# A fused trunk layer on eight cores: another order for the cycle of one head's scan

**Profile.** One profiled execution on the slowest core, in us unless ns is written; L12 is line 12 of the kernel. 1 busy time (PEld: TensorE's weight loads), 2 busy tenths in 40 slices (PEclk: granted clock), 3 DMA queues, 4 the chain that ended last, 5 costly groups with the idle time before them and its releaser, 6 DMA issues.

```text
span 685.7 us, 11983 instructions; the slowest of 8 cores (680.3 to 685.7 us)
## 1 busy us (share of the span) xinstructions
PE 600.7 (88%) x3851; PEld 334.4 (49%) x3911; DVE 302.5 (44%) x538; ACT 251.6 (37%) x406; POOL 143.2 (21%) x219
## 2 busy tenths in 40 slices
PE   0584997896768878999999999999999999999994
PEld 0242454563435644555564444555555555444473
DVE  1395837469495826544446752222222222112343
ACT  2465575766844261322236751111111111112111
POOL 1010215817466330000024500000000000121210
PEclk9896999999989998999999999999999999999998
DMA  8999977563676831994550645666663321000313
GB/s 182 226 206 169 170 116 108 97 147 52 140 107 143 206 135 25 230 204 81 81 101 4 105 62 90 102 103 101 103 104 60 58 43 29 1 0 5 120 50 135
DMA packets 18075, 72.01 MB, mean 105 GB/s; under 512 B 2400, under 2 KB 7648, under 8 KB 13024
## 3 DMA queue, kind: packets, MB, share of 16 engines
q0 software_dynamic: 7440, 44.70, 42.0%
q1 hardware_dynamic: 10576, 26.55, 12.5%
HBM read 108.07 MB, written 7.86 MB: 169 GB/s over the span
## 4 chain that ended last, share of the span: by engine, by line
PE 76%; DMA 10%; DVE 5%; issue 5%; ACT 2%; POOL 1%; DVEq 0%; POOLq 0%; ACTq 0%; SPq 0%
PE ps L483 44%; PE ps L701 12%; DMA first<-w_ada 8%; PE ps L677 5%; PE ps L686 4%; PE ps L544 3%; DMA xT<-x 2%; PE ps L652 1%; PE ps L552 1%; DVE xT L1125 1%; DVE ntmp L977 1%; PE ps L497 1%; PE ps L579 1%; POOL sbf L1194 1%; PE ps L606 0%
## 5 line engine op out<-in xcount | busy, mean ns | idle before, releaser
L483 PE MATMUL ps<-hT,ring 128*128 128x512 bf16 (+1 forms) x1691 | 318.8, 345 | 11.4 <-DMA ring<-w_head 4.3
L483 PEld LDWEIGHTS ps<-hT,ring 128*128 128x128 bf16 x1728 | 168.3, 98 | 151.4 <-issue 14.9
L1117 DVE TENSOR_TENSOR actT<-ps,silt 128x512 bf16<-128x512 f32 (+1 forms) x66 | 39.8, 602 | 141.3 <-PE ps L483 140.4
L882 ACT ACTIVATE silt<-ps 128x512 f32<-128x512 f32 (+1 forms) x66 | 34.6, 525 | 144.9 <-PE ps L483 144.9
L701 PE MATMUL ps<-actT,fow 128*128 128x512 bf16 (+1 forms) x390 | 71.9, 343 | 0.3
L1109 DVE SCALAR_TENSOR_TENSOR xT<-ps,modT,xT 128x512 f32<-128x512 f32 (+1 forms) x48 | 31.3, 660 | 75.2 <-PE ps L701 65.7
L739 ACT ACTIVATE sqb<-xT 128x512 bf16<-128x512 f32 (+1 forms) x48 | 26.7, 558 | 94.5 <-DVE xT L1109 91.7
L701 PEld LDWEIGHTS ps<-actT,fow 128*128 128x128 bf16 x396 | 38.8, 98 | 32.7
L497 PE MATMUL ps<-scT,first 128*128 128x2 bf16 x384 | 11.9, 165 | 30.6 <-DMA first<-w_ada 30.6
L1134 POOL DMA_DIRECT2D ring<-wffin x11 | 5.9, 536 | 142.9 <-PE ps L483 130.4
L686 PE MATMUL ps<-mergedT,ring 128*128 128x512 bf16 (+1 forms) x189 | 35.3, 343 | 0.2
(11 more groups left out here) (142 smaller groups left out, 726.0 us busy)
## 6 DMA issues: line engine op xcount, KB each, us to landing
first<-w_ada POOLq DMA_DIRECT2D x12, 1024.0 KB, 13.8
ring<-wffin POOLq DMA_DIRECT2D x11, 1024.0 KB, 9.2
xT<-x SPq DMA_DIRECT2D x8, 1024.0 KB, 10.2
ring<-w_mrg POOLq DMA_DIRECT2D x8, 768.0 KB, 11.8
fow<-wffout POOLq DMA_DIRECT2D x6, 704.0 KB, 13.3
y<-xT SPq DMA_DIRECT2D x8, 512.0 KB, 3.5
ring<-w_head POOLq DMA_DIRECT2D x4, 768.0 KB, 15.6
st<-Xb SPq DMA_DIRECT2D x8, 320.0 KB, 6.1
```

The costliest lines, as they stand in the source:

```text
L483: ins = pe.matmul(pt[:, 0:n], w[:, kc, :], hT[:, kc, t0:t0 + n], start=kc == 0, stop=kc == KC - 1)
L882: act.activation(silt[:, N[it] % 2, 0:n], ps_of(of, 0)[:, 0:n], AF.Silu, bias=0.0, scale=1.0).then_inc(a_ff, 1)
L1117: dve.tensor_tensor(actT[:, j, t0:t0 + n], ps_of(of, 1)[:, 0:n], silt[:, N[it] % 2, 0:n], ALU.mult).then_inc(v_act, 1)
```

**Old kernel.**

- median of 3 runs: 686.21 us (685.98 to 686.85)
- the profiled execution: 687.34 us; span of its slowest core 685.7 us
- TensorE busy, slowest core: 600.7 us (88%)
- VectorE, ScalarE, GpSimd busy: 302.5, 251.6, 143.2 us
- TensorE busy from 0 to 80 us: 42.1 of 80 us
- TensorE busy from 100 to 260 us: 128.5 of 160 us
- TensorE busy from 360 to 680 us: 313.6 of 320 us
- chain that ended last: TensorE 76%, DMA 10%, VectorE 5%, issue 5%

**Computes.**

```python
def trunk_layer(x, mod, s0_fwd, s0_bwd, grid, lb, norm1_g, w_in, hgrn_norm_g, w_branch_a,
                pool_w, pool_scale, w_branch_b, w_out, norm2_g, w_ffn_in, w_ffn_out):
    shift1, scale1, gate1, shift2, scale2, gate2 = [m[:, None, :] for m in jnp.split(mod, 6, axis=-1)]
    h = rmsnorm(x, norm1_g) * (1.0 + scale1) + shift1
    zq, zf_fwd, zf_bwd, zi, zog, zpool, zga, zgb = jnp.split(h @ w_in, SPLITS, axis=-1)
    o_a, S_f, S_b = hgrn2_branch(zq, zf_fwd, zf_bwd, zi, zog, lb, hgrn_norm_g, s0_fwd, s0_bwd)
    pm = pool_minus_self_2d(zpool) if grid else pool_minus_self_1d(zpool)
    o_b = jnp.einsum('btgc,gcd->btgd', pm.reshape(B, T, N_POOL_GROUPS, POOL_GROUP), pool_w)
    o_b = o_b.reshape(B, T, D_B) * pool_scale
    merged = jax.nn.sigmoid(zga) * (o_a @ w_branch_a) + jax.nn.sigmoid(zgb) * (o_b @ w_branch_b)
    x = x + gate1 * (merged @ w_out)
    h2 = rmsnorm(x, norm2_g) * (1.0 + scale2) + shift2
    g_part, u_part = jnp.split(h2 @ w_ffn_in, 2, axis=-1)
    return x + gate2 * ((jax.nn.silu(g_part) * u_part) @ w_ffn_out), S_f, S_b
```

**Modification.** The list is put in another order. In a cycle, `po` of head hh now stands ahead of the second `kq` of head hh + 1; its `nm` and `on` move into the next cycle, behind the scores; `gs` of both directions stands straight behind the scores, and `u`/`st` and the `ex` of the second direction behind it. `zog` 1 moves ahead of the first cycle, and the other filling and the `ada` blocks are placed anew. At the start `rm` 2 moves ahead of `xn` 2, the bias copy `hb` moves from VectorE to ScalarE, and the bias of the queries becomes an item of its own (`eq`). The first `mb` items wait for their own token group in place of all three. Some items at the start of the FFN change places.

```diff
@@ -114,39 +114,46 @@
 
     order += [("ada", 2), ("rms", 0, 0), ("ada", 3), ("gm", 0), ("rs", 0), ("pf", 0, 0), ("pq", 0, 0), ("xn", 0)]
     order += [("rms", 0, 1), ("gm", 1), ("rs", 1), ("pf", 0, 1), ("pq", 0, 1), ("rm", 0), ("rms", 0, 2), ("gm", 2), ("rs", 2), ("xn", 1)]
-    order += [("rm", 1), ("pf", 0, 2), ("pq", 0, 2), ("xn", 2), ("ada", 0), ("ada", 1), ("hb",), ("ev", 0), ("mod", 0, 0)]
-    order += [("rm", 2), ("ev", 1), ("gl", 0), ("mod", 0, 1)]
+    order += [("rm", 1), ("pf", 0, 2), ("pq", 0, 2), ("rm", 2), ("xn", 2), ("ada", 0), ("ada", 1), ("hb",), ("ev", 0), ("mod", 0, 0)]
+    order += [("ev", 1), ("gl", 0), ("eq", 0), ("eq", 1), ("mod", 0, 1)]
     v = [("v", i) for i in range(NT)]
     order += v[0:4] + [("gs", 0, 0)] + v[4:8] + [("mod", 0, 2), ("ex", 0, 0)] + v[8:]
-    order += [("gs", 0, 1), ("kq", 0, 0), ("ex", 0, 1), ("kq", 0, 1), ("zog", 0)]
+    order += [("gs", 0, 1), ("ex", 0, 1), ("kq", 0, 0), ("zog", 0), ("zog", 1), ("kq", 0, 1)]
     zp = [("zp", i) for i in range(NT)]
     p1 = [[("p1", g, tg) for tg in range(3)] for g in range(4)]
     p2 = [[("p2", g, tg) for tg in range(3)] for g in range(4)]
-    late = [[[("zog", 1)], [("zog", 2)], zp[0:1], zp[1:2]], [[("zog", 3)], zp[2:4], zp[4:5], []], [zp[5:6], zp[6:7], zp[7:8], zp[8:9]]]
+    fill = [[[("zog", 2)], [("zog", 3)], zp[0:1]], [zp[1:3], zp[3:4], zp[4:6]], [zp[6:7], zp[7:8], zp[8:9]]]
     for hh in range(3):
         nx = hh + 1
-        on = [[("on", hh - 1, tg)] if hh >= 1 else [] for tg in range(3)]
-        order += [("tr", hh, 0, 0), ("tr", hh, 0, 1)] + on[0]
-        for tg in ((0, 1, 2) if hh == 0 else (2,)):
-            order += [("pg", nx, tg, 0), ("sg", nx, tg, 0), ("pg", nx, tg, 1), ("sg", nx, tg, 1)]
-        order += [("gl", nx)] + ([("ada", 4)] if hh == 0 else [])
-        order += [("sc", hh, 0, 0), ("sc", hh, 1, 0), ("pq", nx, 0), ("sc", hh, 2, 0), ("tr", hh, 1, 0)] + late[hh][0] + [("tr", hh, 1, 1)]
-        order += [("sc", hh, 0, 1), ("pq", nx, 1), ("sc", hh, 1, 1), ("sc", hh, 2, 1), ("gs", nx, 0), ("pq", nx, 2), ("ada", 5 + 2 * hh)]
-        order += [("u", hh, 0, 0), ("u", hh, 0, 1), ("st", hh, 0), ("ex", nx, 0)] + late[hh][1]
-        order += [("gs", nx, 1), ("u", hh, 1, 0), ("u", hh, 1, 1), ("st", hh, 1)] + on[1]
-        order += late[hh][2] + [("ex", nx, 1)] + late[hh][3]
-        order += [("u", hh, 2, 0), ("u", hh, 2, 1), ("st", hh, 2)] + on[2] + [("kq", nx, 0)]
-        order += [(kind, nx + 1, 0, dr) for dr in range(2) for kind in ("pg", "sg")] if hh < 2 else []
-        order += [("ada", 6 + 2 * hh), ("kq", nx, 1), ("end", hh)] + [("po", hh, tg) for tg in range(3)]
-        order += [("nm", hh, 0), ("nm", hh, 1), ("pg", nx + 1, 1, 0) if hh < 2 else zp[9], ("nm", hh, 2)]
-        order += [("sg", nx + 1, 1, 0), ("pg", nx + 1, 1, 1), ("sg", nx + 1, 1, 1)] if hh < 2 else []
+        gate = [[("pg", nx, tg, dr), ("sg", nx, tg, dr)] for tg in ((0, 1, 2) if hh == 0 else (1, 2)) for dr in range(2)]
+        if hh == 0:
+            order += gate[0] + [("tr", 0, 0, 0), ("tr", 0, 0, 1)] + gate[1]
+            gate = gate[2:]
+        else:
+            order += [("tr", hh, 0, 0), ("tr", hh, 0, 1)]
+        order += gate[0] + [("sc", hh, 0, 0), ("sc", hh, 1, 0)] + gate[1] + [("sc", hh, 2, 0)] + gate[2] + [("tr", hh, 1, 0)]
+        order += gate[3] + [("gl", nx), ("tr", hh, 1, 1), ("sc", hh, 0, 1), ("sc", hh, 1, 1), ("sc", hh, 2, 1)]
+        if hh == 0:
+            order += [("pq", nx, 0), ("gs", nx, 0), ("pq", nx, 1), ("pq", nx, 2), ("ada", 4), ("gs", nx, 1)] + fill[0][0]
+            order += [("u", hh, 0, 0), ("u", hh, 0, 1), ("st", hh, 0)] + fill[0][1] + [("ex", nx, 0), ("ex", nx, 1), ("ada", 5)]
+        else:
+            order += [("nm", hh - 1, 0), ("nm", hh - 1, 1), ("pq", nx, 0), ("gs", nx, 0), ("pq", nx, 1), ("nm", hh - 1, 2), ("pq", nx, 2)]
+            order += [("ex", nx, 0), ("gs", nx, 1)] + fill[hh][0] + [("ada", 5 + 2 * hh)]
+            order += [("u", hh, 0, 0), ("u", hh, 0, 1), ("st", hh, 0), ("ex", nx, 1), ("on", hh - 1, 0)]
+        order += [("u", hh, 1, 0), ("u", hh, 1, 1), ("st", hh, 1)] + (fill[hh][1] + [("on", hh - 1, 1), ("on", hh - 1, 2)] if hh >= 1 else [])
+        order += [("u", hh, 2, 0), ("u", hh, 2, 1), ("st", hh, 2)] + fill[hh][2] + [("kq", nx, 0)]
+        order += [("pg", nx + 1, 0, 0), ("sg", nx + 1, 0, 0), ("pg", nx + 1, 0, 1)] if hh < 2 else []
+        order += [("po", hh, tg) for tg in range(3)] + [("kq", nx, 1)]
+        order += [("sg", nx + 1, 0, 1)] if hh < 2 else []
+        order += [("ada", 6 + 2 * hh), ("end", hh)]
+    order += [("nm", 2, 0), ("nm", 2, 1), zp[9], ("nm", 2, 2)]
     order += [("mg", 0, 0), ("tr", 3, 0, 0), ("tr", 3, 0, 1), ("on", 2, 0), ("mg", 0, 1), ("sc", 3, 0, 0), ("sc", 3, 1, 0)]
     order += [("mg", 0, 2), ("sc", 3, 2, 0), ("tr", 3, 1, 0), ("ada", 11), p1[0][0], ("tr", 3, 1, 1), ("sc", 3, 0, 1)] + p1[0][1:3]
     order += [("sc", 3, 1, 1), ("sc", 3, 2, 1), ("pm", 0), ("u", 3, 0, 0), ("u", 3, 0, 1), ("st", 3, 0), ("on", 2, 1)] + p2[0] + p1[1]
     order += [("u", 3, 1, 0), ("u", 3, 1, 1), ("pm", 1), ("st", 3, 1), ("on", 2, 2), ("mg", 1, 0), ("u", 3, 2, 0), ("u", 3, 2, 1)]
     order += [("st", 3, 2)] + p2[1] + [("mg", 1, 1), ("end", 3)]
-    order += [("po", 3, tg) for tg in range(3)] + p1[2] + [("pm", 2), ("mg", 1, 2)] + p2[2] + [("nm", 3, 0), ("nm", 3, 1), ("nm", 3, 2)]
-    order += p1[3] + [("on", 3, 0), ("pm", 3), ("on", 3, 1), ("on", 3, 2)] + p2[3]
+    order += [("po", 3, tg) for tg in range(3)] + p1[2] + [("pm", 2), ("mg", 1, 2)] + p2[2] + [("nm", 3, 0), ("nm", 3, 1)]
+    order += p1[3][0:2] + [("nm", 3, 2), p1[3][2], ("on", 3, 0), ("on", 3, 1), ("pm", 3), ("on", 3, 2)] + p2[3]
     for n_ in range(8):
         for tg in (range(3) if n_ < 7 else MID):
             if n_ >= 2:
...
@@ -162,8 +169,8 @@
         order += [wo[1][3 + q], mk[0][q]]
     order += [mk[0][3], wo[1][6], ("ra", 1, 1), mk[0][4], wo[1][7], mk[0][5]]
     order += [("ff", 0, 2), mk[0][6], mk[0][7], ("ff", 1, 2), ("rb", 1, 1), ("fs", 0, 2), mk[1][0], mk[1][1], ("fe", 0, 2), ("fs", 1, 2)]
-    order += [("ff", 0, 0), mk[1][2], mk[1][3], ("fe", 1, 2), ("fs", 0, 0), ("ff", 1, 0), mk[1][4], mk[1][5], ("fe", 0, 0), ("fs", 1, 0)]
-    order += [("ff", 2, 2), mk[1][6], mk[1][7], ("fe", 1, 0), ("fs", 2, 2), ("ff", 2, 0), ("fe", 2, 2), ("fs", 2, 0), ("fe", 2, 0)]
+    order += [("ff", 2, 2), mk[1][2], mk[1][3], ("fe", 1, 2), ("fs", 2, 2), ("ff", 0, 0), mk[1][4], mk[1][5], ("fe", 2, 2), ("fs", 0, 0)]
+    order += [("ff", 1, 0), mk[1][6], mk[1][7], ("fe", 0, 0), ("fs", 1, 0), ("ff", 2, 0), ("fe", 1, 0), ("fs", 2, 0), ("fe", 2, 0)]
     order += [(kind, j, 1) for j in range(3) for kind in ("ff", "fs", "fe")]
     order += [(kind, j, tg) for j in range(3, FC) for tg in range(3) for kind in ("ff", "fs", "fe")]
     for tg in range(3):
...
@@ -179,7 +186,7 @@
-PSUM_POOL = lambda it: "g" if (it[0] == "zog" and it[1] >= 1) or (it[0] == "ada" and it[1] >= 4) or (it[0] == "mg" and it[1] < 2) else "s" if it[0] in ("rms", "hb", "ada") else "f" if it[0] in ("pf", "pq") and it[1] == 0 else POOL_OF.get(it[0], "all")
+PSUM_POOL = lambda it: "g" if (it[0] == "zog" and it[1] >= 2) or (it[0] == "ada" and it[1] >= 4) or (it[0] == "mg" and it[1] < 2) else "s" if it[0] in ("rms", "hb", "ada") else "f" if it[0] in ("pf", "pq") and it[1] == 0 else POOL_OF.get(it[0], "all")
...
@@ -392,7 +399,7 @@
-                "ada": ((v_mod, n),), "v": ((a_v, n),), "rms": ((a_rs, 2 * n - 1),), "hb": ((v_hb, 1),), "rb": ((a_rs, 6 + 2 * n - 1),),
+                "ada": ((v_mod, n),), "v": ((a_v, n),), "rms": ((a_rs, 2 * n - 1),), "hb": ((a_hb, 1),), "rb": ((a_rs, 6 + 2 * n - 1),),
...
@@ -668,8 +675,8 @@
                 elif kind == "mb":
                     _, n_, tg = it
                     t0, n, g = TGS[tg]
-                    pe.wait_ge(v_oa, 12)
-                    pe.wait_ge(a_ob, N[("p2", 3, 2)])
+                    pe.wait_ge(v_oa, N[("on", 3, tg)])
+                    pe.wait_ge(a_ob, N[("p2", 3, tg)])
                     for sub, src in ((0, oaT), (1, obT)):
                         pt = bank_for(it, sub)
                         w = wtile(k, 2 * KC * 128 + 512 * sub, (4, 128))
...
@@ -774,14 +781,22 @@
                         act.wait_ge(t_full, full(it, tg))
                         act.activation(oaT[:, hh, t0:t0 + n], ps_of(it, tg)[:, 0:n], AF.Silu, bias=0.0,
                                        scale=1.0).then_inc(a_zog, 1)
+                elif kind == "hb":
+                    act.wait_ge(t_full, full(it, 0))
+                    act.copy(hb[:].rearrange("p j g -> p (j g)"), ps_of(it, 0)[:, 0:6]).then_inc(a_hb, 1)
                 elif kind == "ev":
                     g = it[1]
                     c = slice(1024 * g, 1024 + 256 * g)
                     act.wait_ge(v_rm, 6 + 3 * g)
-                    act.wait_ge(v_hb, 1)
+                    act.wait_ge(a_hb, 1)
                     for dr in range(2):
```

(9 more changed lines are left out.)

**Outcome.** Slower: a run takes 0.98% more time than it did.

| | before | after |
|---|---|---|
| median device time | 686.24 us (685.98 to 686.85) | 693.96 us (692.95 without the disturbed execution; 692.53 to 694.96) |
| ratio after to before | | 1.0098, 95% interval 1.0070 to 1.0127 |
| profiled execution, and its slowest core's span | 687.34, 685.7 us | 692.95, 691.4 us |
| TensorE busy, slowest core | 600.7 us (88%) | 610.9 us (88%) |
| TensorE busy from 100 to 260 us | 128.5 of 160 us | 129.1 of 160 us |

A forecast was written before the change was run, and what follows sets the result against it. TensorE was taken to bound the kernel, though not full from 100 to 260 us. Terms 5 + 3.4 + 1 + 1 + 1 + 3 made 14 us, counted as 11 after new waits: 675 us, range 665 to 684.

The forecast's parts named there:

- Some turns into new waits: In the cycles: part of the 14 us gained returns as new waits, above all for states behind both scans; 11 us counted.
- The way to the other side: Recurrence behind both scans delays updates, state copies, output products some 4 us in three cycles, loads collide; near 691 us; slower 0.10.
- Norm and squares: TensorE's waits for output squares and norms, 100 to 260 us: moved behind the next scores, about 5 of 6.6 us go.
- The 3.4 us for the projection's bank: TensorE's wait for a projection's bank, 100 to 260 us: all goes, its eviction no longer behind the exponentials' wait.
- Modulation loads: TensorE's waits for modulation weights, 100 to 260 us: 3 of 10.8 us go, much of the first cycle's wait stays.
- Updates: TensorE's waits for PSUM banks held by the state recurrence, 100 to 260 us: little change, 1 of 9.4 us goes.
- Fewer table changes on ScalarE: ScalarE changes tables less often, since log, norm and exponentials come together; no size of its own.
- Start, merge and FFN: Start saves about 1 us by bias copy and earlier bank reading, merge about 1 of 2.1 us, FFN almost nothing.

**Why the prediction was wrong.**

The prediction said 675 us, 11 us faster, from waits of TensorE that the new order would hide. The kernel took 693.96 us beside 686.24, so it was 19 us off and on the wrong side.

**The main cause.** In the new order VectorE starts the next head's keys and queries straight behind the last state update, while GpSimd is still writing the scaled state copies that the output products need. The last copies of the second and third cycle took 3.1 us each in place of 0.44; the output products waited 7.8 to 10.6 us for copies on every core, where they had waited 0.4 to 1.1. With one wait added, so that VectorE holds the keys until the copies are written, the ratio to the kernel before fell from 1.0098 to 1.0008 (687.11 us): 6.2 us less than the changed kernel, and the same as before. The output products then waited 1.5 to 2.4 us, and the second and third cycle together fell from 86.7 to 76.1 us (mean of the cores). Part of that is clock: the output products of these two cycles ran at a granted clock of 0.50 to 0.67 in the changed kernel and took 3.3 to 4.2 us, and at 1.00 with the keys held, 2.3 us. In the third cycle they had run low on seven of eight cores before the change too (0.55 to 0.66).

**The step that failed** is "Some turns into new waits, for the states behind both scans above all, so I count 11 us": what the new order would bring in new waits, put at 3 us of the 14 gained. The wait for the state copies alone came to 9.2 us (mean of the cores; 0.6 before). The prediction had its place nearly right, its cause wrong and its size too small. It summed what leaves TensorE's list of waits and priced VectorE's instructions one by one, but not what they meet on GpSimd. The profile of the kernel before had the clue: on core 1 the same ten state outputs that take 6 us now took 9.5 us there, beside the queries and the other direction's keys and queries, where nothing waited.

**The way to the other side.** It was named as 691 us, by updates, copies and output products 4 us later behind both scans, with the loads colliding too. The number is near, the mechanism is not: with the second direction's scan put back behind the first updates the kernel took 697.68 us (ratio 1.0164), 4.5 us more than the changed one. The place of that scan is a gain.

**Norm and squares, 5 us of 6.6.** These waits, 5.4 us on the mean of the cores, went from TensorE's list altogether. In their place came waits for the masking of scores that the kernel before did not have, 2.0 us ahead of scores and 0.8 ahead of the sums of squares (means of the cores), which the prediction put at nothing. The 3.4 us for the projection's bank went as predicted. Neither showed in the time of its cycle: the stretch from the first value projection to the end of the first cycle went from 73.1 to 75.9 us, with a wait of 3.6 to 5.9 us on every core for a modulation load, where none had been longer than 1.1 us.

**Modulation loads, 3 us off 10.8.** The 10.8 us was the longest of the eight cores. Their mean was 7.5 us and rose to 9.1 (5.4 to 7.5 us in the three kernels with the old cycles, 9.1 to 9.6 in the three with the new cycles and the loads as they are), and the longest wait moved into the first cycle, where the prediction had expected one to stay. So this term had the wrong sign. It mattered little for the time: with the first block used earlier these waits fell to 3.5 us, but the wait for the state copies rose from 9.2 to 12.2, and the ratio was 1.0077 (1.4 us less, not clear of noise); on top of the held keys it gave nothing (ratio 1.0009).

**Updates, 1 us off 9.4.** It was 2.6 us (mean of the cores, 10.7 to 8.1), more than counted.

**Fewer table changes on ScalarE.** This came true, from 28 table loads to 20 on every core (35.9 to 25.7 us), but the kernel with the keys held has 20 as well and is no faster than the one before, so no run shows that it shortened anything.

**Start, merge and FFN: 1 + 1 + almost nothing.** The parts of the change outside the cycles alone took 682.61 us, 4.2 us less than before (ratio 0.9939), where the prediction had some 2. By the traces of the changed kernel and the one before, the FFN part gave 0.8 us, and the fourth head up to the merge 2.8. The start was 0.6 us shorter, less than it differs from run to run (61.9 to 63.5 us over the eight kernels). The wait ahead of the merge went as predicted, all 2.1 us of it, but the pooling products' wait rose from 1.3 to 4.3. TensorE's idle time in the fourth head's part fell by 0.9 us only; the rest is clock, granted at 0.92 to 1.00 before and 1.00 on all cores after. Which of the edits there did it, the norms that stand among the pooling products or the merge that waits for its own tokens only, no run separates.

**What stays open.** The order of the cycles costs 10.9 us in all (ratio 1.0098 against 0.9939), and the held keys take back 6.2. The other 4.7 us are not settled. Compare the kernel with the held keys with the one that has only the outer parts, as means of the cores. The stretch from the first value projection to the end of the first cycle is 2.1 us longer (75.2 to 73.1 us) with 1.3 us less work in it, the second and third cycle are 3.2 us shorter, and the fourth head's part is 3.0 us longer (45.4 to 42.4). TensorE's waits from 40 to 340 us are equal in sum (39.4 and 39.5 us); what differs is the granted clock from 80 to 270 us, 0.918 against 0.943. The cores also drift apart, with spans from 671.6 to 684.7 us where the kernel before had 680.3 to 685.7, and the time is that of the slowest. The fourth head's part took 47.3 to 48.5 us on three cores, granted 0.90 to 0.91 there, 42.4 to 43.0 us on three others, granted 0.94 to 1.00, and 45.6 and 46.4 us at 0.93 and 0.96 on the last two. No run shows why the clock fell on some cores and not on others.

**What to carry to other kernels.**

Price a reordering by pairs of engines: for every long VectorE instruction with two SBUF inputs, look which GpSimd work runs beside it before and after, and whether anything waits for that work soon. A short filler between a chain's last link and the next long instructions (here 0.9 us of norms) can be what keeps them apart; where it goes, an explicit wait may be cheaper than the collision (here 0.7 us of VectorE's time for 5.4 us of TensorE's, in the third cycle of one core). A list of waits tells neither what the next wait behind each will be nor at what clock the work between them will run. And read such a list on several cores: the largest wait of one core (10.8 us) was 7.5 us on the mean.

**What the runs showed of the hardware.**

A GpSimd copy of 128x128 that takes 0.44 us was held for 3.0 to 3.26 us by two VectorE instructions of 1.5 us in a row, both with two inputs in SBUF; it did not get in between them, and on core 1 it ended 0.15 to 0.23 us behind the second. VectorE's queries kept their 1.48 us beside it; its first keys took 1.66 us in place of 1.49. A [128x10] addition on GpSimd, 0.20 us at its shortest, took 2.40 us beside a scan of 2.84 us and ended with it (changed kernel, core 1; before the change the longest was 2.70 us):

```profile
197.91 2.84 DVE L1014 TENSOR_TENSOR_SCAN BBt<-rmask,LFt 128x1280 f32<-128x1280 bf16 x1
...
198.34 2.40 POOL L1178 TENSOR_TENSOR h1c<-lsv,cols 128x10 f32<-128x10 f32 x1
```
